# Decode attention's key groups: two behind each of the last eight slabs of the input projection, eight in the first phase of the recurrence

### What does this kernel compute?

```python
k_past = cache_k[l][page_table].reshape(DB, past, DA_HEADS, 2, DA_QK)   # DB = 8, past = 2048, pages of 128
lp = jnp.einsum('bqhmd,bkhmd->bhmqk', q, k_past)                         # the key groups
attn = _diff_weights(concat([lp, ln]) * DA_SCALE, lam)                   # two softmax maps per head
out = jnp.einsum('bhqk,bkhe->bqhe', attn[..., :P], v_past) + ...         # the value groups
```

### What was edited?

Slabs 10 to 17 keep one key group each (0 to 7); slabs 18 to 25 get two each (8 to 23). The first eight `decode(pe)` calls of the first phase take the groups 24 to 31, and the next eight (the last two levels and the solve) take nothing; value groups stay at the calls where they were. ScalarE copies the quarters out after slabs 17, 21 and 25 and in the solve. In the order of SyncE the store of the last rows (`shift_out`) moves from before group 18 to before group 26.

```diff
+        DOUBLED = 18
+
+        def key_groups(j):
+
+            return (j - 10,) if j < DOUBLED else (2 * j - DOUBLED - 10, 2 * j - DOUBLED - 9)
+
         def input_tensor(pe):
...
-                    decode_keys_tensor(pe, j - 10)
+                    for k in key_groups(j):
+                        decode_keys_tensor(pe, k)
...
-                if j in (17, 25):
-                    decode_logits_scalar(act, j // 25)
+                if j in (17, 21, 25):
+                    decode_logits_scalar(act, (j - 17) // 4)
...
             def __init__(self):
                 self.n = N_IN - 10
+                self.keys = key_groups(N_IN - 1)[-1] + 1
 
             def __call__(self, pe, count=1):
                 for _ in range(count):
                     if self.n < N_GROUPS:
-                        decode_keys_tensor(pe, self.n)
+                        if self.keys < N_GROUPS:
+                            decode_keys_tensor(pe, self.keys)
+                        self.keys += 1
...
-                if not a and l == 2:
-                    decode_logits_scalar(act, 2)
...
-            for k in range(12, 18):
+            for k in range(12, 26):
                 page_group(k)
             sp.wait_ge(g("drafts"), RC)
             sp.dma_start(shift_out, SHROWS[:, :, :]).then_inc(stored, 16)
-            for k in range(18, 2 * N_GROUPS):
+            for k in range(26, 2 * N_GROUPS):
                 page_group(k)
```

### What did one profiled run look like?

How to read it: one execution, slowest core, us unless ns; L and a number is a source line. 1 busy time by engine, 2 the same in 40 slices (tenths; PEclk the granted TensorE clock), 3 DMA queues, 4 the chain that set the end, 5 groups by cost and what they waited for, 6 DMA issues and landing times.

```text
span 1246.4 us, 30074 instructions
## 1 busy us (share of the span) xinstructions
PE 1198.8 (96%) x12826; PEld 1081.2 (87%) x12826; DVE 818.2 (66%) x1155; ACT 491.0 (39%) x754; POOL 89.3 (7%) x89
## 2 busy tenths in 40 slices
PE   9999999999999999998978898899999999999996
PEld 8999999999999988885546445599999999999995
DVE  4875995798467535254654544587895698579754
ACT  5432443244244325333443335233742244235423
POOL 0000000000020200000450012002000000000011
PEclk9999999999999999998989999999999999999998
DMA  6323222222224757645754899661233222422211
GB/s 209 113 97 110 102 94 94 102 102 102 102 75 141 278 170 246 228 137 160 231 163 147 287 295 302 229 232 53 70 111 109 102 102 72 143 74 102 102 35 69
DMA packets 56725, 177.41 MB, mean 142 GB/s; under 512 B 7185, under 2 KB 7442, under 8 KB 47250
## 3 DMA queue, kind: packets, MB, share of 16 engines
q1 hardware_dynamic: 53426, 169.48, 40.2%
q10 hardware_dynamic: 3168, 6.02, 1.4%
HBM read 164.64 MB, written 10.83 MB: 141 GB/s over the span
## 4 chain that ended last, share of the span: by engine, by line
PE 85%; DVE 5%; SPq 3%; issue 2%; ACT 2%; DMA 2%; POOL 1%; ACTq 0%; DVEq 0%; POOLq 0%
PE banks L385 36%; PE banks L590 29%; PE banks L1293 3%; PE banks L2036 2%; SPq L3123 2%; PE banks L408 2%; PE banks L1040 2%; PE banks L1588 1%; PE banks L2106 1%; PE banks L2301 1%; PE banks L2293 1%; SPq L3115 1%; PE banks L1612 1%; DMA scratch<-early_gates 1%; PE banks L2268 1%
## 5 line engine op out<-in xcount | busy, mean ns | idle before, releaser
L364 DVE TENSOR_TENSOR weights_lo<-weights_raw,weights_hi 128x1024 fp32r<-128x1024 f32 (+1 forms) x90 | 105.9, 1186 | 124.4 <-ACT weights_hi L356 123.8
L356 ACT ACTIVATE weights_hi<-weights_raw 128x1024 fp32r<-128x1024 f32 (+1 forms) x90 | 90.8, 1018 | 196.6 <-PE banks L385 173.1
L385 PE MATMUL banks<-hidden_hi,weights_hi 128*128 128x260 f32 x576 | 116.3, 283 | 0.0
L385 PE MATMUL banks<-hidden_hi,weights_lo 128*128 128x260 f32 x576 | 115.5, 282 | 0.0
L385 PE MATMUL banks<-hidden_lo,weights_hi 128*128 128x260 f32 x576 | 115.5, 282 | 0.0
L385 PE MATMUL banks<-x_hi,weights_hi 128*128 128x260 f32 x544 | 112.4, 288 | 0.4 <-DVE weights_lo L334 0.4
L385 PE MATMUL banks<-x_hi,weights_lo 128*128 128x260 f32 x544 | 109.5, 283 | 0.0
L385 PE MATMUL banks<-x_lo,weights_hi 128*128 128x260 f32 x544 | 109.5, 283 | 0.0
L385 PEld LDWEIGHTS banks<-x_hi,weights_hi 128*128 128x128 f32 x544 | 84.1, 188 | 13.3 <-issue 11.7
L590 PE MATMUL banks<-x_sums_hi,more_weights_hi 128*128 128x260 f32 x320 | 90.6, 283 | 0.0
L590 PE MATMUL banks<-x_sums_hi,more_weights_lo 128*128 128x260 f32 x320 | 90.5, 283 | 0.0
(11 more groups left out here) (412 smaller groups left out, 3017.4 us busy)
## 6 DMA issues: line engine op xcount, KB each, us to landing
cache_pages<-in_cache_k SPq DMA_DIRECT2D x128, 256.0 KB, 3.6
weights_raw<-in_gate_up_b SPq DMA_DIRECT2D x22, 1024.0 KB, 4.8
weights_raw<-in_gate_up_a SPq DMA_DIRECT2D x21, 1024.0 KB, 4.8
cache_pages<-in_cache_v SPq DMA_DIRECT2D x64, 256.0 KB, 3.7
weights_raw<-in_w_in SPq DMA_DIRECT2D x13, 1024.0 KB, 6.4
projected<-in_cache_v SPq DMA_DIRECT2D x48, 256.0 KB, 3.6
weights_raw<-in_down_a SPq DMA_DIRECT2D x8, 896.0 KB, 4.6
weights_raw<-in_down_b SPq DMA_DIRECT2D x8, 896.0 KB, 4.6
```

The costliest lines, as they stand in the source:

```text
L356: nc.scalar.activation(WH[pr.slot(i, k)][:, 0:nk, :], RAW[slot][:, 0:nk, P * (k % 2):P * (k % 2) + P], ACT.Copy).then_inc(split_hi, 1)
L364: nc.vector.tensor_tensor(WL[pr.slot(i, k)][:, 0:nk, :], RAW[slot][:, 0:nk, P * (k % 2):P * (k % 2) + P], WH[pr.slot(i, k)][:, 0:nk, :].bi ...
L385: mm = nc.tensor.matmul(acc[s][:, a, 0:HALF], w[slot][:, t, :], x[:, k0 + t, HALF * a:HALF * a + HALF], start=begins and t == tiles[0] and ...
```

### What were the times without the change?

| what | before |
|---|---|
| median of 3 runs | 1245.95 us (1245.18 to 1252.97) |
| the profiled execution | 1248.23 us, span 1246.4 us |
| PE, PEld, DVE, ACT, POOL busy | 1198.8, 1081.2, 818.2, 491.0, 89.3 us |
| key matmuls (L2036), first and last start | 443.9 and 658.2 us |
| end of the last slab of the input projection | 561.4 us |
| a key page of 256 KB, issue to landing, median | 3.6 us |
| last issue of one value group to first of the next, SyncE | 706.28 to 707.99 us |
| two DMAs of the gate rows (L1673) in the first phase | on the chain at 586.01 us (2.94 us) and 618.35 us |
| TensorE clock granted, 580:600, 600:620, 620:640, 640:660 us | 0.83, 1.00, 0.83, 1.00 |
| DMA moved, 450:475, 475:500, 740:760 us | 192, 248, 298 GB/s |

### What happened to the run time?

The edit cost 1.2% of the run time.

With the change the kernel takes 1263.4 us (median of 4 runs, 1260.5 to 1264.6) against 1246.9 us before (4 runs, 1245.2 to 1253.0): 1.0123 times as long, 95% interval 1.0099 to 1.0147. The profiled execution took 1263.94 us, with a span of 1262.2 us, 15.8 us over the span before.

What follows compares the result with a forecast made beforehand. It took TensorE to bound the input projection, and GpSimd, VectorE and DMA the first phase up to 618 us. Terms: 8 + 5 - 5 - 2 = +6 us, taken down to +5: 1251 us, 8 chances in 10 between 1243 and 1258.

Steps and rivals of the forecast that it cites:

- Eight groups' work costs 8 us, all of it: Input projection: TensorE is the limit without a gap, so eight more key groups add 8 us, all on the path.
- Waiting for pages, 5 us: Input projection: second group's pages land late, TensorE waits 0.3 to 1.4 us at each of seven slabs; 5 us taken.
- Five groups leave the chain of the first phase and give back 5 us: First phase, 631.83 to 657.70 us: five of the removed key groups stand on the chain and give back 5 us.
- The gate rows' transfer gives back 2 us: First phase: the 5.26 us transfer ran beside key pages that now come earlier; 2 us back.
- Nothing later changes: Behind the first phase: the prediction's sum has no term for it.

### Why was the prediction wrong?

The prediction said +5 us, with a range up to +12; it was +16.5 by the medians and +15.8 in the traces.

**The main cause: the pages of two groups a slab could not be brought in time.** Between 500 and 580 us TensorE waited five times for key pages, 6.1 us in all, and two slabs behind the longest waits took 7.4 and 7.5 us in place of 6.0 because the granted clock had fallen, 2.9 us more. In the traces the last group of the projection ended 17.3 us later than before: some 7 us are the eight groups' work, and some 10 us the waits and what followed them. With the same groups and the same issues, but a sixteenth of their bytes, those 10 us went: the projection ended 10.4 us earlier and the kernel took 1253.2 us in place of 1263.4. With the same bytes in one issue for each group, in place of four issues and four reads of page ids, the waits stayed at 5.7 us and the kernel at 1264.9 us. So the bytes decide, and not the issuing. The ring of two groups has its part, by the order of the loads: none may start before a group is used, and then 2 MB must land within a slab of 6 us and the little behind it. (A longer ring was not run.) Between one late pair and the next the queues moved 312 GB/s; averaged from 500 to 579.7 us it is 235 GB/s, for SyncE also waited for a free slot (seven times, 25.6 us in all).

Step by step:

- *Eight groups' work costs 8 us, all of it.* Right. Dummy groups of the same shape behind slabs 18 to 25 of the kernel before ended the projection 7.4 us later.
- *Waiting for pages, 5 us.* Near in size, by a mechanism that doesn't hold. The waits were 6.1 us. The prediction had the second group of a pair there 9.3 us after the first one of the pair before, added up from SyncE's issue times; read from the timeline it was about 9.7 us at four of the five waits and 11.5 us at the one with the store of the values among the loads. But with a single issue for each group the waits stay, so that this sum came out near is partly luck. With the store of the values behind the pages the projection was 2.3 us shorter.
- *Five groups leave the chain of the first phase and give back 5 us.* Wrong, and the largest single miss. With dummy groups at all eight emptied places, seven of them from the second gate transfer on, the stretch from there to the first state product took 39.4 us against 40.1 us without them, so the groups' work gave back nothing there; the whole kernel took 1264.8 us against 1263.4, which its interval of 6 us to either side leaves open. Standing on the chain is no proof of a price: in the traces without the groups TensorE had the lower clock for longer (0.87 against 1.00), and products around the empty places took up to twice as long (1.94 us in place of 1.06). That the one made up for the other is argued and not shown.
- *The gate rows' transfer gives back 2 us.* Right: 3.0 us in place of 5.3. It is the larger part of the 3.6 us by which the phase is shorter in the trace, where 7 us were forecast for the two steps together. Where the rest comes from is open; the same phase was between 95.6 and 101.4 us long in the traces taken. The times of many runs point to the same size: the kernel with a sixteenth of the page bytes and the places empty took 1253.2 us, and the kernel before with dummy groups in the slabs and all its groups in the phase 1256.6 us (10 runs each), while in their traces the projection ended within 0.5 us of each other. So some 3.4 us came back behind the projection, by an estimate from these two.
- *Nothing later changes.* The last stretch up to the output projection was 2.1 us longer after. Over the experiments it is 172 to 176 us without an order, so this is as much as one execution differs from another.

Summed over the trace: 0.4 (before the stretch) + 16.9 (of it 7 work, 6.1 waits, 2.9 clock, the rest in matmuls that start anew behind a wait) - 3.6 + 2.1 = 15.8 us. Against the +6 us that the prediction's terms add up to (taken down to +5), the supply was short by about 5 us (1.1 waits, 2.9 clock, 0.9 matmuls that start anew) and the work too high by 1; the phase was counted 3.4 us too generously; and 2.5 us lie where nothing was forecast and executions differ by as much. The steps that failed are thus two: the clock behind the waits, which was left out, and the five groups' 5 us, of which the traces show nothing.

Open: whether the clock costs anything by itself. With the waits covered three of six runs took 1254.3 to 1254.9 us, and the others 1260.9 us or more; the one traced was of the slower ones. Open too: how much of the supply is the two slots of the ring and how much the queues' rate.

### What carries over to other kernels?

Before work that brings its own loads is put into a dense stretch, compare two lengths there: from the use of a slot to the landing of what replaces it with everything else that is in the queues, and from that use to the next. Where the first is the longer one, the price can be paid at many pairs (here at five) and not once, and a wait of two microseconds may be followed by three at the lower clock. Work taken out of a stretch that waits for other engines may give back nothing of itself, as here; ask what its transfers were in the way of.

### What was not expected of the hardware?

- A wait of 1.7 us behind one key group of 1.07 us was enough to have TensorE run the next 3 us at half its clock (0.64 us a pair of matmuls against 0.40); in another run a wait of the same 1.7 us was not. Waits of 1.4 us or less for the pages of a pair never were in the slabs of these traces. The longest slow stretch, in a slab of 8.6 us, came behind a wait of 2.1 us; one of 2.9 us was followed by a slab of 7.3 us.
- One DMA of 1 MB in place of four of 256 KB, with no ids read between, changed neither the waits much (5.7 against 6.1 us) nor the time (1264.9 against 1263.4 us).
- With seven groups of matmuls more in 40 us of the first phase the granted clock there was 1.00 in place of 0.87 (0.83 to 0.96 in the five traces without them), and the stretch was no longer (39.4 against 40.1 us).
